# VectorE operands held in PSUM, the head norm applied by VectorE, a second S5 buffer, and value weights loaded in 2 KB pieces

**Trace summary.** How to read it: one execution, slowest core, us unless ns; L and a number is a source line. 1 busy time by engine, 2 the same in 40 slices (tenths; PEclk the granted TensorE clock), 3 DMA queues, 4 the chain that set the end, 5 groups by cost and what they waited for, 6 DMA issues and landing times.

```text
span 3420.7 us, 52032 instructions
## 1 busy us (share of the span) xinstructions
PE 3321.5 (97%) x20368; PEld 2945.6 (86%) x20368; DVE 2356.8 (69%) x2479; ACT 1469.3 (43%) x1504; POOL 431.8 (13%) x309
## 2 busy tenths in 40 slices
PE   7999999999989999999989999999999999999998
PEld 3599999899978888888878888888888888888887
DVE  6689988877676666656666567657677766666554
ACT  2256565444444444433354443443434444444332
POOL 1036677700200000000000000000002100000000
PEclk9999999999999999999999999999999999999999
DMA  9874455578735555567724444555555555555554
GB/s 380 346 306 173 165 184 216 203 302 307 265 134 186 194 185 193 186 246 265 259 99 169 164 162 180 187 185 190 186 194 190 185 193 187 190 190 182 192 190 147
DMA packets 126274, 706.34 MB, mean 206 GB/s; under 512 B 14160, under 2 KB 41424, under 8 KB 47840
## 3 DMA queue, kind: packets, MB, share of 16 engines
q1 hardware_dynamic: 115808, 695.96, 55.1%
q10 hardware_dynamic: 10368, 9.02, 0.8%
HBM read 702.83 MB, written 2.10 MB: 206 GB/s over the span
## 4 chain that ended last, share of the span: by engine, by line
PE 82%; DVE 8%; DMA 2%; POOL 2%; issue 2%; SPq 2%; ACT 1%; DVEq 0%; ACTq 0%; POOLq 0%
PE acc L639 44%; PE acc L640 24%; PE acc L636 4%; PE acc L638 4%; PE acc L637 4%; DVE ring_lo L1490 2%; SPq L543 1%; DVE ring_raw L1512 1%; DMA ring_raw<-w_ada 1%; DMA s_c_sb<-s_c 1%; POOL s_x L2215 1%; POOL s_w L2216 1%; PE p_norm L685 1%; ACT ring_hi L1006 0%; POOL s_prod L2225 0%
## 5 line engine op out<-in xcount | busy, mean ns | idle before, releaser
L639 PE MATMUL acc<-h_split,ring_hi 128*128 128x512 f32 x4736 | 1656.0, 392 | 9.2 <-DVE h_split L1552 4.5
L1490 DVE TENSOR_TENSOR ring_lo<-ring_raw,ring_hi 128x2048 fp32r<-128x2048 f32 (+2 forms) x560 | 1266.2, 2263 | 545.2 <-ACT ring_hi L1006 544.4
L640 PE MATMUL acc<-h_split,ring_lo 128*128 128x256 f32 x4736 | 1337.6, 282 | 0.0
L1006 ACT ACTIVATE ring_hi<-ring_raw 128x2048 fp32r<-128x2048 f32 (+2 forms) x560 | 1040.0, 1861 | 410.2 <-DMA ring_raw<-w_down 150.4
L639 PEld LDWEIGHTS acc<-h_split,ring_hi 128*128 128x128 f32 x4736 | 891.8, 188 | 197.4 <-issue 9.7
L640 PEld LDWEIGHTS acc<-h_split,ring_lo 128*128 128x128 f32 x4736 | 897.9, 190 | 0.4
L639 PE MATMUL acc<-ffn_split,ring_hi 128*128 128x512 f32 x1408 | 488.2, 390 | 0.0
L2157 POOL TENSOR_TENSOR sq_sum<-sq_sum,tile 128x256 f32<-128x256 f32 x60 | 76.5, 1275 | 2570.6 <-ACT tile L1032 2570.6
L640 PE MATMUL acc<-ffn_split,ring_lo 128*128 128x256 f32 x1408 | 397.1, 282 | 0.0
L636 PE MATMUL acc<-h_split,ring_hi 128*128 128x256 f32 x1152 | 329.9, 286 | 10.4 <-DVE ring_lo L1490 7.5
L637 PE MATMUL acc<-h_split,ring_hi 128*128 128x256 f32 x1152 | 323.8, 281 | 0.0
(11 more groups left out here) (384 smaller groups left out, 3993.1 us busy)
## 6 DMA issues: line engine op xcount, KB each, us to landing
ring_raw<-w_ff SPq DMA_DIRECT2D x88, 1024.0 KB, 4.8
ring_raw<-w_down SPq DMA_DIRECT2D x64, 1024.0 KB, 4.8
ring_raw<-w_ffb SPq DMA_DIRECT2D x56, 1024.0 KB, 4.8
ring_raw<-w_mix SPq DMA_DIRECT2D x48, 1024.0 KB, 4.8
ring_raw<-w_ada SPq DMA_DIRECT2D x32, 1024.0 KB, 10.8
ring_raw<-w_heads SPq DMA_DIRECT2D x32, 1024.0 KB, 4.8
ring_raw<-w_ret SPq DMA_DIRECT2D x32, 1024.0 KB, 5.2
ring_raw<-w_glu SPq DMA_DIRECT2D x32, 1024.0 KB, 5.0
```

Of the source, the lines that this page charges most:

```text
L639: mm(dst[:], hi[s][:, t, :], moving[:, k, :], start=start, stop=False, skip_group_check=True)
L640: return mm(dst[:, T:], lo[s][:, t, :], moving[:, k, 0:T], start=False, stop=stop, skip_group_check=True)
L1006: run(hi[s][:, 0:n, :], raw[s][:, 0:n, :], COPY).then_inc(hi_done, 1)
L1490: tt(lo[s][:, 0:n, :], raw[s][:, 0:n, :], hi[s][:, 0:n, :], SUB).then_inc(lo_done, 1)
```

**Starting point.**

- three runs, us: 3418.79, 3423.25, 3416.71; median 3418.79
- the profiled execution: 3422.44 us, its span 3420.7 us
- busy share of the span: PE 97%, DVE 69%, ACT 43%, POOL 13%
- chain that ended last: PE 82%, DVE 8%, DMA 2%, POOL 2%, issue 2%, SPq 2%
- GB/s in the first three slices of 85.5 us: 380, 346, 306
- GB/s in slices of 4 us from 28 to 92 us: 420, 342, 387, 422, 426, 341, 384, 424, 416, 346, 381, 420, 426, 350, 382, 420
- DVE in the opening: the last two modulation rows are summed from 140.79 to 145.22 us, `normed` written at 145.80 us
- PE's waits at acc from 0 to 1000 us, for ACT normed: 15.0 us, 5 times

**Computes.**

```python
mod = silu(c) @ w_ada + b_ada                      # 6 x 2048; scale and shift of the norm first
h = rmsnorm(x, g[0]) * (1 + sc_m) + sh_m
q, k, v, g_ret, u, gate_r, gate_s = split(h @ w_in)
q, k = rope(q), rope(k) * 128 ** -0.5              # 8 heads of 128, value heads of 256
ret = head_group_norm(retention(q, k, v))          # causal, decay per head
y_ret = (silu(g_ret) * ret) @ w_ret_out
y_ssm = gelu(s5_ssm(u, ...))                       # 64 groups, complex diagonal scan over tokens
y_s5 = glu_a * sigmoid(glu_b)                      # glu_a, glu_b = y_ssm @ w_s5_glu
y = (sigmoid(gate_r) * y_ret + sigmoid(gate_s) * y_s5) @ w_out
```

**Change tried.**

`g_t`, `qk_sin`, `s5_v` and the `val_a`/`val_b` of `ret` lose their places in SBUF: the gate and the retention output are read by VectorE from the PSUM bank in which TensorE left them, `qk_sin` lives in the bank `p_turn`, and the second S5 product is written over the bank `p_z`. ScalarE no longer copies them out, and TensorE's waits for those banks follow VectorE's reads. The head norm, before an Identity of ScalarE with a shift that VectorE prepared, is a `tensor_scalar` of VectorE. `s5_w` exists twice. In the opening the value weights come four rows of tiles at a time (2 KB contiguous; the last eight tiles' second half in two loads of 1 KB), and of each pair of modulation rows the scale comes and is used first.

```diff
+    ph["ret"] = Phase(4, [(W, KT)] * 8, 4)
...
-            s5_w = sb(shared, "s5_w", [P, 2, T])
-            s5_v = sb(shared, "s5_v", [P, 2, T])
+            s5_w = [sb(shared, f"s5_w{i}", [P, 2, T]) for i in range(2)]
...
-                    qk_sin = sb(retention, "qk_sin", [P, 2, T])
                     qk_rot = sb(retention, "qk_rot", [P, 2, T])
-                    g_t = sb(retention, "g_t", [P, 2, T])
...
+        qk_sin = p_turn[:].rearrange("p (c t) -> p c t", c=2)
...
-                for j, row in enumerate((k, KT + k)):
+                for j, row in enumerate((KT + k, k)):
...
-            def value_weights(two):
-
-                quad, part = divmod(two, 2)
-                if two == 2:
+            def value_weights(first, n):
+
+                quad, part = divmod(first, 4)
+                if quad == 1:
                     sp.wait_ge(c_set, 1)
                 if quad >= 2:
-                    sp.wait_ge(v_step, 4 * (quad - 2) + 2 * part + 2)
-                for n in range(4):
+                    sp.wait_ge(v_step, 4 * (quad - 1))
+                for b in range(4):
                     for half in range(2):
-                        at = stored["heads"].offsets[V_BLOCK[n // 2]]
-                        src = dram["w_heads"][2 * (n % 2) + half, at:at + 2 * KT * P * P].rearrange(
-                            "(j p c) -> p j c", j=2, p=P)[:, :, 2 * P * two:2 * P * (two + 1)]
-                        dst = wv[quad % 2][n][:, 2 * half:2 * half + 2, 2 * part:2 * part + 2, :].rearrange("p j k c -> p j (k c)")
-                        sp.dma_start(dst, src).then_inc(wv_in[quad % 2][part], 16)
+                        at = stored["heads"].offsets[V_BLOCK[b // 2]]
+                        src = dram["w_heads"][2 * (b % 2) + half, at:at + 2 * KT * P * P].rearrange(
+                            "(j p c) -> p j c", j=2, p=P)[:, :, P * first:P * (first + n)]
+                        dst = wv[quad % 2][b][:, 2 * half:2 * half + 2, part:part + n, :].rearrange("p j k c -> p j (k c)")
+                        sp.dma_start(dst, src).then_inc(wv_in[quad % 2][part // 2], 16)
 
             modulation_rows(0)
-            for two in range(KT // 2):
-                value_weights(two)
-                for k in range(max(1, 2 * two), 2 * two + 2):
+            for first, n in ((0, 4), (4, 4), (8, 4), (12, 2), (14, 2)):
+                value_weights(first, n)
+                for k in range(max(1, first), first + n):
                     modulation_rows(k)
...
-            def product(p, g, o, pieces, last=None):
-
-
-                count = p.out_count(g, o)
+            def product(p, g, o, pieces, last=None, bank_free=None):
+
+
                 dst = acc[o % 2]
                 if not p.thirds and o < 2:
                     pe.wait_ge(evac_done, p.thirds_before - 1 + o)
-                if not isinstance(count, int) or count > 2:
-                    pe.wait_ge(evac_done if p.thirds else sum_done, count - 2)
...
+                if bank_free is not None:
+                    pe.wait_ge(*bank_free)
+                else:
+                    count = p.out_count(g, o)
+                    if not isinstance(count, int) or count > 2:
+                        pe.wait_ge(evac_done if p.thirds else sum_done, count - 2)
...
-                    if kt % 2 == 0:
-                        pe.wait_ge(wv_in[quad % 2][kt // 2], 128 * (quad // 2 + 1))
+                    if kt == 0:
+                        pe.wait_ge(wv_in[quad % 2][0], 128 * (quad // 2 + 1))
+                    elif k == KT - 2:
+                        pe.wait_ge(wv_in[1][1], 128)
...
-                    pe.wait_ge(*((R["g"], n) if some(n) else (evac_done, ph["u"].outs * ph["u"].iters)))
+                    pe.wait_ge(*((R["gated"], n) if some(n) else (evac_done, ph["u"].outs * ph["u"].iters)))
...
-            pe.wait_ge(R["qk"], HEADS)
-            pe.wait_ge(R["g"], HEADS)
+
+            def ret_bank(p, g, m):
+
+                if 2 <= m < 6:
+                    return evac_done, p.out_count(g, m - 2)
+                if opening(g) and m < 2:
+                    return (R["gated"] if m else R["qk"]), HEADS
+                return m_done, 4 * g + (m - 1 if m < 2 else m - 5)
+
             for g in bodies(pe, p, first=1):
                 for m in range(8):
                     last = None
                     if opening(g) and m == 4:
                         pe.wait_ge(R["done"], HEADS - 1)
                         last = (R["done"], HEADS, 2)
-                    product(p, g, m, [(m, 0, 16, ret_flat if m >= 4 else h, 0)], last)
+                    product(p, g, m, [(m, 0, 16, ret_flat if m >= 4 else h, 0)], last, ret_bank(p, g, m))
...
+                        product(p, g, m, [(m, 0, 16, h, 0)], None, (m_done, KT - 1 + m) if m < 2 else None)
...
-            def ret_gate(n):
-
-                act.wait_ge(R["g"], n)
+            def ret_gate(g, m, n):
+
+                product_done(ph["heads"], g, m - 1)
                 if some(n - 1):
                     act.wait_ge(R["out"], n - 1)
-                run(g_act[:], g_t[:], ACT.Tanh, scale=0.5).then_inc(R["tanh"], 1)
+                run(g_act[:].rearrange("p j t -> p (j t)"), acc[1][:], ACT.Tanh, scale=0.5).then_inc(R["tanh"], 1)
...
-            def ret_normed(n):
-                act.wait_ge(R["scale"], n)
-                for s in range(2):
-                    ins = run(o_t[:, s, :], p_o[:, s * T:(s + 1) * T], ACT.Identity, bias=gn_shift[:, s:s + 1],
-                              scale=gn_mean[:, s, 1:2])
-                ins.then_inc(R["normed"], 1)
...
-            def ret_g(p, g, m, n):
-                if some(n):
-                    act.wait_ge(R["gated"], n)
-                product_done(p, g, m)
-                run(g_t[:].rearrange("p j t -> p (j t)"), acc[1][:], COPY).then_inc(R["g"], 1)
...
-                    else:
-                        d = 4 * g + (m - 4)
-                        if not isinstance(d, int) or d >= 2:
-                            act.wait_ge(m_done, d - 1)
-                        evac(p, g, m, m, (val_a, val_b)[m % 2][:])
...
-            def row_pair(k):
-
-                p, first = ph["ada"], 2 * (k % 2)
-                for j in (first, first + 1):
-                    ada(raw[j][:].rearrange("p k c -> p (k c)"), raw_in[j], slot_free[j], p.uses(k // 2, j), j)
-                for j in (first, first + 1):
-                    dve.wait_ge(slot_free[j], p.uses(k // 2, j))
-                at = slice(k, k + KT + 1, KT)
-                own.step(stt(mod[:, at], ada_sum[:, first:first + 2], 0.5, b_ada[:, at], MUL, ADD))
-                own.step(stt(gain[:, 0, k:k + 1], mod[:, KT + k:KT + k + 1], 1.0, gains[:, 0, k:k + 1], ADD, MUL))
+            def first_row(k, j, at):
+
+                p, slot = ph["ada"], 2 * (k % 2) + j
+                ada(raw[slot][:].rearrange("p k c -> p (k c)"), raw_in[slot], slot_free[slot], p.uses(k // 2, slot), slot)
+                dve.wait_ge(slot_free[slot], p.uses(k // 2, slot))
+                return stt(mod[:, at:at + 1], ada_sum[:, slot:slot + 1], 0.5, b_ada[:, at:at + 1], MUL, ADD)
...
-                row_pair(k)
+                own.step(first_row(k, 0, KT + k))
+                own.step(stt(gain[:, 0, k:k + 1], mod[:, KT + k:KT + k + 1], 1.0, gains[:, 0, k:k + 1], ADD, MUL))
                 if k == 0:
                     inverse_std(1)
-                stt(normed[:, k, T:], x[:, k, :], gain[:, 0, k:k + 1], rstd[:], MUL, MUL).then_inc(n_done, 1)
+                own.step(stt(normed[:, k, T:], x[:, k, :], gain[:, 0, k:k + 1], rstd[:], MUL, MUL))
+                first_row(k, 1, k).then_inc(n_done, 1)
...
-                    if not isinstance(s, int) or s >= 1:
-                        dve.wait_ge(scan_done, s)
+                    if not isinstance(s, int) or s >= 2:
+                        dve.wait_ge(scan_done, s - 1)
                     cos, sin = waves_of(i)
-                    z = p_z[:].rearrange("p (c t) -> p c t", c=2)
-                    tt(s5_w[:], z, cos, MUL)
-                    tt(s5_v[:], z, sin, MUL).then_inc(z_used, 1)
+                    w, z = s5_w[i % 2], p_z[:].rearrange("p (c t) -> p c t", c=2)
+                    tt(w[:], z, cos, MUL)
+                    own.step(tt(z, z, sin, MUL))
+                    tt(w[:, 0, :], w[:, 0, :], z[:, 1, :], ADD)
+                    tt(w[:, 1, :], w[:, 1, :], z[:, 0, :], SUB).then_inc(z_used, 1)
                     dve.wait_ge(z_used, s + 1)
-                    tt(s5_w[:, 0, :], s5_w[:, 0, :], s5_v[:, 1, :], ADD)
-                    own.step(tt(s5_w[:, 1, :], s5_w[:, 1, :], s5_v[:, 0, :], SUB))
                     decay = s5_r[:, one(s)].to_broadcast([P, T])
-                    v.tensor_tensor_scan(s5_w[:, 0, :], decay, s5_w[:, 0, :], 0.0, MUL, ADD)
-                    v.tensor_tensor_scan(s5_w[:, 1, :], decay, s5_w[:, 1, :], 0.0, MUL, ADD).then_inc(s5_scanned, 1)
+                    v.tensor_tensor_scan(w[:, 0, :], decay, w[:, 0, :], 0.0, MUL, ADD)
```

(69 more changed lines are left out.)

**Predicted.** TensorE was taken to set the time nearly everywhere, VectorE in heads, transfers in the opening. Gains of 15 us (heads and retention output), 4 and 1 us (opening) made 20 us: 3399 us, range 3388 to 3411 us.

**After the run.** Faster: a run takes 1.0% less time than it did.

The changed kernel takes 3384.77 us (median of 4 runs, 3380.44 to 3387.22) against 3420.57 us, the median of four runs of the kernel before (3416.71 to 3423.25): 35.8 us less. The ratio is 0.9895, with a 95% interval of 0.9878 to 0.9912. The profiled execution took 3380.44 us, which is the fastest of the four.

What follows compares the result with a forecast made beforehand.

Steps and rivals of the forecast that it cites:

- VectorE is the limit in heads, and its operands in SBUF are dear: Heads and retention output: VectorE sheds some 2.3 us per head, 18 us over eight heads, and 11 us over 16 m_ret.
- Of this, 15 us come back: Heads and retention output: TensorE regains 15 us, since waits for ScalarE, GpSimd and the turn from heads to output stay.
- The S5 buffer: S5 work: the sum held no term for a second buffer; waits for GpSimd were taken to stay.
- TensorE can take back no more than about 24 us: Ceiling on the gain: TensorE's idle time, 13.8 us waiting for masked scores plus 10.2 us for ring_lo.
- The opening: 4 us from larger pieces, 1 us from the scale row: Transfer-bound opening: larger value-weight pieces save 4 us of a possible 8; scale row first saves 1 us at its end.
- The strongest other side, bursts of 4 MB that starve VectorE: Opening 12 us longer; banks held longer leave a gain of 3 us; 3428 us in all; chance of slower 0.03.

**Why the prediction was right about the direction and wrong about the size.**

The forecast was 3399 us, 20 us faster, with 3388 to 3411 us as the range. Measured were 3384.77 us, 35.8 us faster, 3.2 us below the range.

The main cause of the gain is that VectorE, which was busy 96.00 of 100 us in heads, no longer makes TensorE late. TensorE's waits between 200 and 800 us fell from 29.4 to 2.4 us, and with them went four stretches in which TensorE's clock was granted at half, some 5.5 us more (an estimate: 13 products fewer in each 3.4 us, by the 19 and 32 that start at the half and the full clock). Each of three parts put alone on the kernel before gained: the operands in PSUM and the norm on VectorE in heads 18.4 us (3405.93 against 3424.28 us), the operands in PSUM in retention output 9.1 us (3415.15 us), the S5 part 14.4 us (3409.84 us).

- **VectorE is the limit in heads, and its operands in SBUF are dear.** Right. The gate fell from 1764 to 674 ns, the rotation's sum from 1250 to 686 ns, the retention's split from 1272 to 678 ns and m_ret from some 1200 to 409 ns. Less 2 x 539 ns for the norm and plus the 1050 ns of gn_shift, that is 2.2 us per head (2.3 forecast), and 12.7 us for the 16 m_ret (11 forecast). The dear operations share a form, two inputs in SBUF while GpSimd works, and even gn_shift, of 128x2 elements, took 1050 ns, where the reciprocal of as many elements just before it, with one input, took 158 ns. The size is not what made them dear, nor two inputs in SBUF by themselves: in the kernel before, the same operation as m_ret on the same 128x256, also with both inputs in SBUF, takes 422 ns from 700 to 800 us, where GpSimd does nothing (0.00 in the window's fifth busy time; columns: length; busy PE, PEld, DVE, ACT, POOL; clock; DMA share; GB/s):

```profile
L1847 DVE SCALAR_TENSOR_TENSOR val_b<-val_b,val_a 128x256 f32<-128x256 f32 x11 | 4.6, 422 | 0.6 <-ACT val_b L1019 0.4
...
700.00:800.00 100.00, 99.75 (x861) 99.24 (x860) 82.09 (x86) 49.56 (x58) 0.00 (x0) 1.00 0.81 305
```

The Trainium skill, in SBUF — State Buffer, Who interferes with whom, says that a VectorE instruction with two SBUF inputs contends with a GpSimd instruction that reads SBUF; the trace agrees, with 1764 against 674 ns for the gate once one input lay in PSUM.
- **Of this, 15 us come back.** This step failed: some 23 us came. The forecast weighed 29 us of VectorE's work against the 24.0 us that TensorE waited for scores and ring_lo, and counted 15 us on the ground that waits for ScalarE, GpSimd and the turn from heads to output would stay. With only the second S5 buffer taken back out of the whole change the kernel took 3394.53 us, 26.0 us less than before (3420.54 us in those runs); less 1 us at most for the opening and 1.7 us for the S5 product in PSUM, some 23 us are left for these parts. In that kernel's trace the waits that the 15 us were counted from are 15.4 us shorter (24.0 us before; 8.6 us with the new wait for m_ret's bank). What the forecast put at nothing came on top: 4.1 us of TensorE's other waits (5.4 to 1.3 us), which did not stay, and the four stretches at half clock, some 5.5 us. Put alone on the kernel before, the heads part sheds 17.8 us of VectorE (8 x 2.22 us) and gave 18.4 us, the retention output part sheds 12.7 us and gave 9.1 us; in each, three of the four stretches at half clock are gone, so some 4 us of its gain are TensorE's clock and not VectorE's time handed on.
- **The S5 buffer.** It had no term in the sum, as waits for GpSimd were taken to stay, and this was the second failed step. Between 200 and 700 us VectorE stood idle 14.5 us for GpSimd to finish with the one buffer, in stages that VectorE limits. Taken out of the changed kernel, the buffer cost 9.8 us, and 7.5 us of TensorE's waits came back (2.4 to 9.9 us); with the S5 product in PSUM but one buffer the kernel before gained only 1.7 us, with both 14.4 us. So the 35.8 us are some 23 us for heads and retention output, 9.8 us for the buffer, 1.7 us for the S5 product and 1 us at most for the opening, where the forecast had 15, nothing, nothing and 5.
- **TensorE can take back no more than about 24 us.** This ceiling failed too: the stretch from the first product of u to the first of glu became 35.9 us shorter. The 24.0 us were only the two largest waits of 29.4 us, and behind four of them TensorE's clock was granted at half for a further 3.4 us, in one of which 19 products started instead of 32. Of the 35.9 us, 27.0 are waits and some 5.5 the clock; 3.4 us stay open.
- **The opening: 4 us from larger pieces, 1 us from the scale row.** The first term was wrong, and the second is not shown, as no run takes the two apart: both together are worth 1 us at most. The changed kernel starts u's first product 0.9 us earlier and ScalarE's last copy of the opening at 146.2 us instead of 146.9 us, but with the same new opening and one S5 buffer that first product came at 155.7 us, later than the 154.6 us of the kernel before. With the old opening put back into the changed kernel the time was 3386.41 us, which can't be told from 3384.77 us. The rate from 100 to 120 us is 399 GB/s where it was 400: the faster rate between the dips did not last throughout, and from 60 to 80 us VectorE, busy 19.48 of 20 us in both kernels, seems to set the pace of the rows.
- **The strongest other side, bursts of 4 MB that starve VectorE.** Between 60 and 80 us the rate did fall, from 385 GB/s in the kernel before to 363, but it was made up before the opening's end (374 and 376 GB/s over the first 160 us). Banks held longer did turn into a wait, 7.3 us for m_ret, where retention output was changed alone, and 5.1 us in the whole change with one S5 buffer; in the whole change TensorE waits for none of the banks that VectorE now reads.

**What to carry to other kernels.**

In a stage in which one engine is busy for nearly all of the time, price every microsecond that it works or waits, whoever it waits for, and expect most of it back in the time until the next engine is full: here 18.4 us for 17.8 us and 9.1 us for 12.7 us of work, 9.8 to 13 us for 14.5 us of waiting. Read the granted clock behind each of TensorE's waits too, as part of those gains was its clock. Look for a buffer that two engines pass back and forth: its wait shows on the limiting engine's own list, not on that of the engine at the end of the chain. Where GpSimd works beside VectorE, look for VectorE operations that take twice what their size asks, and try one input in PSUM.

**What the runs showed of the hardware that was not expected.**

Four of TensorE's idle stretches cost more than the wait itself shows: behind each the granted clock was 0.55 to 0.57 for 3.4 us, a price of some 1.4 us each that no row of waits carries. One of them was a wait of 2.37 us.

The stage out1, whose code the change leaves alone, ran faster in the profiled execution after: 25 us held 223 products where the kernel before had 214, at a granted clock of 1.00 in both and without waits. From windows of the changed kernel, of the kernel before, and of the changed kernel with the old opening put back:

```profile
840.00:865.00 25.00, 25.00 (x223) 25.00 (x222) 16.83 (x11) 11.75 (x13) 6.12 (x5) 1.00 0.78 303
```

```profile
875.00:900.00 25.00, 25.00 (x214) 25.00 (x214) 15.58 (x10) 11.29 (x15) 5.26 (x5) 1.00 0.70 257
```

```profile
835.00:860.00 25.00, 25.00 (x214) 25.00 (x213) 18.07 (x12) 11.34 (x15) 4.77 (x5) 1.00 0.77 287
```

Its products span 91.7 us before (851.6 to 943.3 us) and 88.1 us after (815.0 to 903.1 us), so this is worth some 3 us of the 42.0 between the two profiled executions (0.5 us of the 3.6 is a shorter wait). None of the other profiled kernels shows it (214 or 215 products), and the profiled execution after was the fastest of its four runs, by 2.5 us; whether it belongs to the changed program or to that one execution stays open.
